# Gathering tokens for two expert pairs with the token rows stationary, and expert weights in half-buffer transfers

**Profiler page.** The page is one execution under the profiler, slowest core; times in us unless marked ns, Lnnn a source line. Parts: engine busy times, 40 slices in busy tenths (PEclk is TensorE's granted clock), DMA queues, the critical chain, the costliest instruction groups (busy, mean ns, idle before and its releaser), DMA issues.

```text
span 1135.1 us, 18395 instructions
## 1 busy us (share of the span) xinstructions
PE 1088.0 (96%) x7746; PEld 763.2 (67%) x7746; DVE 514.0 (45%) x1043; ACT 408.9 (36%) x765; POOL 20.8 (2%) x20
## 2 busy tenths in 40 slices
PE   7999999999999999999899999999999899999996
PEld 6998898988854444444389979888896544444442
DVE  5675765467662111111267667654584711111113
ACT  5457564546212111111244566544471211111112
POOL 0001000000000000000000010000010000000000
PEclk9999999999998999999989999999999999999998
DMA  8641622325597999999926325422257979999993
GB/s 283 225 152 44 223 76 77 144 79 178 193 387 299 425 427 426 425 428 427 414 80 220 134 62 183 143 79 76 75 187 288 387 301 428 426 429 427 426 427 161
DMA packets 63416, 291.55 MB, mean 257 GB/s; under 512 B 3773, under 2 KB 7141, under 8 KB 42341
## 3 DMA queue, kind: packets, MB, share of 16 engines
q1 hardware_dynamic: 62240, 286.01, 63.4%
q10 hardware_dynamic: 1093, 4.34, 1.0%
HBM read 289.29 MB, written 1.05 MB: 256 GB/s over the span
## 4 chain that ended last, share of the span: by engine, by line
PE 91%; DVE 3%; issue 2%; ACT 2%; DMA 1%; POOL 1%; POOLq 0%; SPq 0%; ACTq 0%; DVEq 0%
PE bank L1084 20%; PE bank L642 10%; PE bank L653 10%; PE bank L1124 10%; PE bank L657 10%; PE bank L953 5%; PE bank L600 5%; PE bank L775 3%; PE bank L594 2%; PE bank L1003 2%; PE bank L1058 1%; PE bank L803 1%; PE bank L1004 1%; PE bank L1059 1%; PE bank L802 1%
## 5 line engine op out<-in xcount | busy, mean ns | idle before, releaser
L657 PE MATMUL bank<-xh,W_lo 128*128 128x256 f32 x1008 | 147.2, 286 | 0.0
L657 PEld LDWEIGHTS bank<-xh,W_lo 128*128 128x128 f32 x1008 | 133.4, 194 | 0.1
L1084 PE MATMUL bank<-gdn_body,mv 128*64 128x512 f32 x384 | 126.2, 593 | 0.0
L1644 DVE TENSOR_TENSOR W_lo<-W,w_hi 128x1024 fp32r<-128x1024 f32 (+1 forms) x96 | 93.8, 991 | 10.4 <-ACT w_hi L1235 9.3
L1644 DVE TENSOR_TENSOR W_lo<-W,hi_front 128x1024 fp32r<-128x1024 f32 x62 | 74.2, 1223 | 53.0 <-ACT hi_front L1235 51.8
L1084 PE MATMUL bank<-W,mv 128*64 128x512 f32 x288 | 97.8, 592 | 0.0
L2087 DVE SCALAR_TENSOR_TENSOR zs<-bank,slot_w,zs 128x512 f32<-128x512 f32 x16 | 12.0, 751 | 183.9 <-PE bank L1084 183.9
L642 PE MATMUL bank<-xh,w_hi 128*128 128x256 f32 x576 | 90.0, 292 | 3.4 <-ACT w_hi L1235 3.4
L1235 ACT ACTIVATE w_hi<-W 128x1024 fp32r<-128x1024 f32 (+1 forms) x96 | 79.6, 838 | 22.1 <-PE bank L653 20.2
L653 PE MATMUL bank<-xl,w_hi 128*128 128x256 f32 x576 | 85.4, 284 | 1.5 <-POOL xl L2179 1.5
L1084 PEld LDWEIGHTS bank<-gdn_body,mv 128*64 128x64 f32 x384 | 39.5, 137 | 63.4 <-issue 62.1
(11 more groups left out here) (315 smaller groups left out, 1718.6 us busy)
## 6 DMA issues: line engine op xcount, KB each, us to landing
W<-in_w_in SPq DMA_DIRECT2D x22, 2048.0 KB, 8.6
gdn_body<-in_w_gate SPq DMA_DIRECT2D x12, 2048.0 KB, 15.0
gdn_body<-in_w_up SPq DMA_DIRECT2D x12, 2048.0 KB, 18.3
W<-in_w_down SPq DMA_DIRECT2D x12, 2048.0 KB, 21.9
gdn_body<-in_w_down SPq DMA_DIRECT2D x12, 2048.0 KB, 20.6
W<-in_w_gate SPq DMA_DIRECT2D x10, 2048.0 KB, 18.5
W<-in_w_up SPq DMA_DIRECT2D x8, 2048.0 KB, 18.1
W<-in_w_branch SPq DMA_DIRECT2D x6, 2048.0 KB, 8.5
```

The costliest lines, as they stand in the source:

```text
L657: mm = pe.matmul(o, lo[:, k, :], a_hi[:, k, :], start=False, stop=k == w_rows(j) - 1)
L1084: mm = pe.matmul(o[CAP * odd:CAP * odd + CAP, :], xgT[:, k, CAP * odd:CAP * odd + CAP], w[odd][:, k, :], start=k == 0, stop=k == DK - 1)
L1644: dve.tensor_tensor(lo_half(i), piece_of_w(i), hi_half(i).bitcast(F32), ALU.subtract).then_inc(ev["lo_made"], 1)
```

**Starting point.**

- median of 3 runs: 1137.16 us (1136.54 to 1137.88)
- profiled execution, own time: 1136.91 us
- its span: 1135.1 us
- TensorE (PE) busy: 1088.0 us, 96%
- VectorE (DVE) busy: 514.0 us, 45%
- ScalarE (ACT) busy: 408.9 us, 36%
- DMA rate in the six slices of the page from 369 to 539 us: 425 to 428 GB/s, after 299 in the slice before them
- TensorE's waits for expert weights in the first stage: 0.8 us, one, for an up weight
- read from HBM: 289.29 MB
- granted TensorE clock, mean: 0.98

**Computes.**

```python
def grouped_moe(x, router_w, router_bias, w_gate, w_up, w_down):
    ...   # scores -> best group of 4 experts -> top 2 in it -> comb (T x 16, two entries per token)
    y = jnp.zeros_like(xt)
    for e in range(N_EXPERTS):
        h = jax.nn.silu(xt @ w_gate[e]) * (xt @ w_up[e])
        y = y + comb[:, e:e + 1] * (h @ w_down[e])
...
for l in range(DEPTH):
    ...   # token mixing
    y = grouped_moe(x, router_w, router_bias, exp_w_gate[l], exp_w_up[l], exp_w_down[l])
    x = layer_norm(DN_ALPHA * x + y, ln2_g[l], ln2_b[l])
```

**Modification.**

- The gather has blocks of 128 columns of x (high and low) stationary and the one-hot of four experts (256 columns) moving; what comes out is transposed already. It is done once for two pairs, half of it ahead of HT of each odd pair and half behind it. `xg`, its copy and the eight transposes are gone; the copies of the gathered blocks are shared between ScalarE and VectorE.
- The high and low parts of x are stored in block order when they are made.
- The residual of tile 1, first half, moves from ahead of the first gate to behind the first up; the scatter of even pairs is split, half ahead of HT and half behind it, and the slots of the next odd pair stand behind HT.
- Each weight comes in two transfers of 1 MB, one for each half of its buffer, and each half is given back singly: the first half after half of the group's matmuls.
- Banks of PSUM are assigned anew.

```diff
--- before.py
+++ after.py
@@ -68,8 +68,11 @@
 N_ALL = 9
 ROUND = (3, 4, 5, 6, 0, 1, 2, 7, 8)
 MOE_SLOT = [ROUND[u % N_ALL] for u in range(6 * PAIRS)]
-USED = [MOE_SLOT[:u].count(s) + (PRE // NSLOT if s < NSLOT else 0) for u, s in enumerate(MOE_SLOT)]
-USES = [MOE_SLOT.count(s) + (PRE // NSLOT if s < NSLOT else 0) for s in range(N_ALL)]
+FRONT_USES = [PRE // NSLOT if s < NSLOT else 0 for s in range(N_ALL)]
+TURN_OF = [MOE_SLOT[:u].count(s) for u, s in enumerate(MOE_SLOT)]
+USES = [MOE_SLOT.count(s) * 2 + FRONT_USES[s] for s in range(N_ALL)]
+HALVES = [(u + odd, half) for u in range(0, 6 * PAIRS, 2)
+          for odd, half in (((0, 0), (1, 0), (0, 1), (1, 1)) if TURN_OF[u] else ((0, 0), (0, 1), (1, 0), (1, 1)))]
 J_UQ, J_UKV, J_GATE, J_BR, J_OUT = 8, 9, 10, 16, 19
 N_FRONT = 8
 
@@ -207,16 +210,18 @@
 NBANK = 8
 
 
-FIXED = [("rp1", 2), ("rq", 3), ("XGA0", 0), ("XGB0", 1), ("XTA0", 0), ("XTB0", 1), ("SC0", 1)] + [(f"Y{i}", 4 + i) for i in range(4)]
+FIXED = [("XB00", 0), ("XB01", 1), ("XA00", 2), ("XA01", 3), ("rp1", 6), ("rq", 7), ("SC0", 0)] + [(f"Y{i}", 4 + i) for i in range(4)]
 for _i in range(PAIRS):
-    _a, _b, _c, _d = ((2, 3, 0, 1), (0, 1, 3, 2))[_i % 2]
+    _a, _b = ((2, 3), (0, 1))[_i % 2]
     FIXED += [(f"G{_i}", _a), (f"U{_i}", _b)]
     if _i + 1 < PAIRS:
-        FIXED += [(f"SC{_i + 1}", _a), (f"XGA{_i + 1}", _c), (f"XGB{_i + 1}", _d)]
-    FIXED += [(f"HT{_i}", _a)]
-    if _i + 1 < PAIRS:
-        FIXED += [(f"XTA{_i + 1}", _c), (f"XTB{_i + 1}", _d)]
-    FIXED += [(f"DA{_i}", _b), (f"DB{_i}", _a)]
+        FIXED += [(f"SC{_i + 1}", 0)]
+    if _i % 2 and _i + 1 < PAIRS:
+        FIXED += [(f"XA{_i // 2 + 1}{_j}", 2 + _j) for _j in range(2)]
+    FIXED += [(f"HT{_i}", 1)]
+    if _i % 2 and _i + 1 < PAIRS:
+        FIXED += [(f"XB{_i // 2 + 1}{_j}", 2 + _j) for _j in range(2)]
+    FIXED += [(f"DA{_i}", _a), (f"DB{_i}", _b)]
 BANK_ORDER = FRONT + MIX + BACK
 BANK, BEFORE = {}, [0] * NBANK
 for _i, (_name, _b) in enumerate([(_n, _i % NBANK) for _i, _n in enumerate(BANK_ORDER)] + FIXED):
@@ -350,12 +355,11 @@
         res = fq[:, :, :].rearrange("p (t a) c -> p t (a c)", t=TT)
         lnp, lnp_out = [x[:, :, :].rearrange("p (t a) c -> p t (a c)", t=TT) for x in (fk, mk)]
 
-        xg = o_mla[:, :, :].rearrange("p a b -> p (a b)")
-        xgT = mv[:, :, :].rearrange("p a (b c) -> p (a b) c", c=P)
+        xgT = [o_mla, mv[:, :, :].rearrange("p t (a c) -> p (t a) c", c=T)]
         hs, hh = [zs[:, 2 * i:2 * i + 2, :].rearrange("p a b -> p (a b)") for i in range(2)]
         hT_pair = pt[:, :, :].rearrange("p a b -> p (a b)")[:, 0:512]
         scat = onehot[:, 0:512].rearrange("p (q c) -> p q c", q=2)
-        G = onehot[:, 512:768].rearrange("p (t c) -> p t c", t=TT)
+        G = onehot[:, 512:1024].rearrange("p (t c) -> p t c", t=TT)
         xt_hi = w_hi[:, :, :, :].rearrange("p t k n -> p t (k n)")
         xt_lo = xl[:, :, :].rearrange("p (t k) n -> p t (k n)", t=TT)
         dense_s, dense_h = [mq[:, 4 * i:4 * i + 4, :].rearrange("p (t a) c -> p t (a c)", t=TT) for i in range(2)]
@@ -547,25 +551,25 @@
 
                 sp.wait_ge(gdn_mem_free, l + 1)
                 sp.sem_inc(gdn_mem_seen, 1)
-                for u, s in enumerate(MOE_SLOT):
-                    i, part = u // 6, u % 6
+                for u, half in HALVES:
+                    s, i, part, n = MOE_SLOT[u], u // 6, u % 6, TURN_OF[u]
                     if part < 4:
-                        src = (w_gate if part < 2 else w_up)[bass.ds(l * E + 2 * i + part % 2, 1), :, :]
-                        src = src.rearrange("e (h p k) n -> p (e h) (k n)", p=P, k=4)
+                        src = (w_gate if part < 2 else w_up)[bass.ds(l * E + 2 * i + part % 2, 1), 512 * half:512 * half + 512, :]
+                        src = src.rearrange("e (p k) n -> p e (k n)", p=P)
                     else:
                         src = w_down[bass.ds(l * E + 2 * i + part % 2, 1), :, :].rearrange("e (p k) n -> p e (k n)", p=P)
+                        src = src[:, :, 2048 * half:2048 * half + 2048]
                     if s < NSLOT:
-                        sp.wait_ge(w_free[s], l * USES[s] + (USED[u] + 1))
-                    elif USED[u]:
-                        sp.wait_ge(w_free[s], l * USES[s] + USED[u])
-                    elif s == 7:
+                        sp.wait_ge(w_free[s], l * USES[s] + FRONT_USES[s] + (2 * n + half if n else 1))
+                    elif n:
+                        sp.wait_ge(w_free[s], l * USES[s] + (2 * n - 1 + half))
+                    elif s == 7 and half == 0:
                         arrived(sp, "wo1_1")
                         sp.sem_inc(gdn_mem_seen, 1)
-                    elif s == 8:
+                    elif s == 8 and half == 0:
                         sp.wait_ge(ev["x_mixed"], since("x_mixed") + 4)
                         sp.sem_inc(gdn_mem_seen, 1)
-                    dst = slot_mem(s, 1, DK * F) if part >= 4 else slot_mem(s, 2, 4 * F)
-                    sp.dma_start(dst, src).then_inc(w_loaded[s], 16)
+                    sp.dma_start(slot_mem(s, 2, 4 * F)[:, half:half + 1, :], src).then_inc(w_loaded[s], 16)
 
                 if l + 1 < L:
                     for j in range(NSLOT):
@@ -997,18 +1001,22 @@
                 turn_h(3, (J_OUT + 1) % NSLOT)
                 route(1, 1)
 
-                def gather_tile(o, t, half):
-
-                    c = slice(512 * half, 512 * half + 512)
-                    pe.matmul(o[:, :], G[:, t, :], xt_hi[:, t, c], start=t == 0, stop=False, skip_group_check=True)
-                    return pe.matmul(o[:, :], G[:, t, :], xt_lo[:, t, c], start=False, stop=t == TT - 1, skip_group_check=True)
-
-                def gather(names):
-
-                    for half, (o, done) in enumerate(names):
-                        for t in range(TT):
-                            mm = gather_tile(o, t, half)
-                        mm.then_inc(done, 1)
+                def gather_block(o, j, b, t, start, stop):
+
+                    for part, xs in enumerate((xt_hi, xt_lo)):
+                        mm = pe.matmul(o[:, j * T:(j + 1) * T], xs[:, t, b * P:(b + 1) * P], G[:, t, :],
+                                       start=start and part == 0, stop=stop and part == 1, skip_group_check=True)
+                    return mm
+
+                def gather(q, half):
+
+                    for i in range(2):
+                        name = f"X{'AB'[half]}{q}{i}"
+                        o = claim(pe, name)
+                        for j in range(2):
+                            for t in range(TT):
+                                mm = gather_block(o, j, 4 * half + 2 * i + j, t, t == 0, t == TT - 1)
+                        mm.then_inc(full(name), 1)
 
                 def residual(t, half):
                     o = claim(pe, f"Y{2 * t + half}") if (t, half) != (1, 1) else bank[BANK["Y3"][0]]
@@ -1018,9 +1026,10 @@
 
                 pe.wait_ge(ev["g_first"], since("g_first") + 1)
                 pe.wait_ge(ev["xt_lo_made"], since("xt_lo_made") + 1)
-                first = [claim(pe, f"XG{c}0") for c in "AB"]
-                for half in range(2):
-                    gather_tile(first[half], 0, half)
+                for name, b in (("XB00", 4), ("XB01", 6), ("XA01", 2), ("XA00", 0)):
+                    o = claim(pe, name)
+                    for j in range(2):
+                        gather_block(o, j, b + j, 0, j == 0, False)
                 residual(0, 0)
                 residual(0, 1)
                 o = claim(pe, "rp1")
@@ -1030,26 +1039,24 @@
                 o = claim(pe, "rq")
                 group(o[:, 0:E], [(ones, mask[0]), (ones, mask[1])]).then_inc(full("rq"), 1)
 
-                def turn_gathered(o, half):
-                    for c in range(4):
-                        mm = turn(o[:, c * P:(c + 1) * P], xg[:, 512 * half + c * P:512 * half + (c + 1) * P])
-                    return mm
-
-                def slots(o):
-
+                def slots(i):
+
+                    pe.wait_ge(ev["g_made"], since("g_made") + (i + 1))
+                    o = claim(pe, f"SC{i}")
+                    first = P * (i % 2)
                     for t in range(TT):
-                        turn(o[:, t * P:(t + 1) * P], G[:, t, :].bitcast(F32))
+                        turn(o[:, t * P:(t + 1) * P], G[:, t, first:first + P].bitcast(F32))
                     for odd in range(2):
                         r = CAP * odd
                         for t in range(TT):
-                            mm = pe.matmul(o[r:r + CAP, T:T + 2], G[:, t, r:r + CAP].bitcast(F32), comb_pair[:, t, odd, :],
+                            mm = pe.matmul(o[r:r + CAP, T:T + 2], G[:, t, first + r:first + r + CAP].bitcast(F32), comb_pair[:, t, odd, :],
                                            start=t == 0, stop=t == TT - 1, skip_group_check=True)
-                    return mm
-
-                def scatter(i):
+                    mm.then_inc(full(f"SC{i}"), 1)
+
```

(157 more changed lines are left out.)

**Effect.** Change in run time: +0.33%.

The kernel became slower: 1140.42 us (median of 8 runs, 1139.36 to 1142.12) beside 1137.05 us (8 runs, 1135.83 to 1137.88), a ratio of 1.0033 with a 95% interval of 1.0023 to 1.0042. The profiled execution has a span of 1138.9 us.

What follows compares the result with a forecast made beforehand. TensorE and the DMA weight stream, both nearly full, were taken to bound the expert stage; the smaller gain (TensorE about 6 us, DMA 6.5 us), 6 to 7 us per layer, gives 13 us over two layers: 1124 us, range 1118 to 1133 us.

Steps and rivals of the forecast that it cites:

- the earlier first gate: Start of the expert stage: first gate begins near 346.7 us, 3.2 us earlier, as the chain from 345.21 to 349.94 falls away.
- the gain given to the stream of weights: DMA, 349 to 360 us: half buffers come back near 350.5 instead of 357 us, 6.5 us earlier per layer.
- TensorE's gather for two pairs becomes 2.0 us shorter: TensorE, expert stage: 32 matmuls of 256 columns take 4.2 us in place of 2 x 3.1 us.
- The waits for VectorE of 0.5 us in each even pair: TensorE, even pairs: about 0.5 us of added wait each, where only half a scatter covers VectorE.
- TensorE has about 6 us less per layer: TensorE, expert stage: shorter gathers and earlier gate, less the moved residual and VectorE waits, net about 6 us per layer.
- The residual that moved there: TensorE, behind the first gate: the residual comes back between the matmuls and costs 1.9 us.
- the hole at the start: Weight stream, 349 to 360 us: DMA share 0.33, so 7.4 us idle, because buffers come back only when U0 starts.
- the rate holds with transfers of 1 MB: DMA weight stream: packets stay at 8 KB, so 427 GB/s is kept; a finer transfer may cost something.
- the strongest way to slower that the forecast named: Weight stream: 1 MB transfers lower the rate by 5%, 9.6 us longer per layer, about 1143 us; slower given 0.04.
- the smaller of the two gains counts: Expert stage: of TensorE's and DMA's gains the smaller decides, 6 to 7 us per layer, 13 us for two layers.

**Why the prediction was wrong.**

The forecast was 1124 us, 13 us faster; measured was 1140.4 us, 3.4 us slower. Two steps failed and decide the outcome: the earlier first gate, whose path had a new cost that the sum did not hold, and the gain given to the stream of weights.

The main cause of the slowdown is that new cost: the changed kernel makes the high and low parts of x in block order, reading every fourth element from SBUF. ScalarE's copy of 1024 columns takes 2.05 instead of 1.06 us, VectorE's 2.00 instead of 1.23 us, and VectorE's of 512 columns behind them 1.07 instead of 0.69 us. They stand in series ahead of the router's last steps and of the first gather. With these two copies put back to the order of x and all else of the change kept, the kernel took 1134.0 us and beat the kernel before (1136.5 us beside it), 5.8 us better than the changed kernel did against its own (1140.4 beside 1137.05 us). With the two copies put alone into the kernel before, it took 1143.7 us instead of 1137.6 us, 6.2 us more. Two ways of measuring agree on about 3 us per layer. The Trainium skill, "Advanced Engine Details and Errata", section "Memory Cachelines", bears on it: SBUF serves lines of 16 bytes, and an access that goes to another line each time pays. Every fourth float32 is such a pattern, and the trace agrees, with 1.9 times the time on ScalarE and 1.6 times on VectorE; no other stride was run.

The strided copies are the smaller part of the miss, about 6 of 16 us. Without them the change was still worth 2.4 us and not 13. The other 10 us are the gain of 6.5 us per layer that the forecast gave to the stream of weights: without the strided copies the two stages became 1.8 and 1.5 us shorter.

Step by step:

- That TensorE's gather for two pairs becomes 2.0 us shorter was right: two pairs take 51.64 instead of 53.62 us. The waits for VectorE of 0.5 us in each even pair did not show; TensorE waited for nothing between 395 and 472 us.
- That the first gate would start 3.2 us earlier failed: it started at 349.83 us, before at 349.94 us. Without the strided copies it starts 2.3 to 2.5 us earlier in the stage. The step saw that the chain behind the last gather got shorter, and not that the copies ahead of it, on the same path, got longer.
- That TensorE has about 6 us less per layer came out near, but partly by luck. With the later weight transfers cut to three quarters and all else of the change in place, the stages took 244.9 and 245.2 us, before 251.8 and 251.3 us. None of that is the 3.2 us ahead of the first gate, which started 0.1 and 1.0 us later in the stage. Behind the first gate 7.0 us went away in both layers, where the forecast's terms (6 us, less the residual and the waits) leave some 2 to 3 us. The terms left out that the second pair's gather, too, now lies ahead of the first gate: before, seven gathers of 3.1 us with their transposes stood behind it, and now three of about 4.0 us (2.11 and 1.91 us in two parts), 9.7 us less and not 6. The residual that moved there took 1.12 us and not 1.9, and the gate itself some 1.3 us more, its first half at a lower clock.
- TensorE could not use that gain. With full transfers it ran 4.7 us ahead by the fifth pair, and gave all of it back, and 0.9 us more, in waits for weights in the last three; with the shorter transfers the kernel took 1124.7 us beside 1137.6 us before.
- That the stream of weights would gain 6.5 us per layer by filling the hole at the start failed, in start and in size. The first returned half let the queue go on at 355.50 us, forecast 350.5, before 358.67. Of these 5 us, 3.1 us are the late gate and 1.2 us its first half at a lower clock, which took 4.79 where 3.6 is full speed; and the return hangs on the fifth of the gate's eight steps, not on the fourth. Without the strided copies the queue restarted 5.5 to 5.9 us earlier than before in the stage, close to the forecast, and still the stage ended only 1.5 to 1.8 us earlier. So the stream kept little of its early restart. SyncE's queue (SP), which issues the loads, shows where some of it goes in the changed kernel (start us, time, transfers; the names in front of the arrow are those of the buffers):

```profile
355.50 4.51 SPq L572 DMA_DIRECT2D gdn_body<-in_w_up  x2
360.06 7.32 SPq L572 DMA_DIRECT2D gdn_body<-in_w_down  x4
367.42 0.43 SPq L572 DMA_DIRECT2D gate_lo<-in_w_gate  x1
374.28 0.33 SPq L572 DMA_DIRECT2D W<-in_w_gate  x1
```

  The first 1 MB, about 2.4 us of transfer, is followed by the second only when the up group starts, some 4 us later; and at 367.42 the queue, which works in order, stands until 374.28 for half of a down buffer, while half of `gate_lo` is free behind it (362 GB/s from 370 to 380 us, before 418). A down buffer's first half comes back later than half of the group's matmuls: the release stands behind the seventh of its eight steps, and the group runs from 368.03 to 375.1 us. With the halves asked for buffer by buffer that stretch was at 424 GB/s and the last up weights were used 1.9 us earlier in the stage (240.7 against 242.6 us), but the matmuls behind one wait of 2.67 us ran at a lower clock, and the kernel took 1141.4 us. The loads alone, in the old kernel, shortened the stage by 0.5 to 1.0 us and left the time at 1136.8 us beside 1136.5 us. Without the strided copies the stream did gain, but less than it restarted earlier. From 27 to 97 us into the first stage, the kernel before first, it moved 375 instead of 357 GB/s, 1.26 MB more, or about 3.0 us at 427 GB/s:

```profile
329.86:399.86 70.00, 66.12 (x320) 30.96 (x320) 21.53 (x72) 12.58 (x26) 0.00 (x0) 0.95 0.87 357
```

```profile
328.09:398.09 70.00, 66.75 (x348) 32.33 (x348) 20.48 (x68) 11.89 (x25) 0.00 (x0) 0.98 0.93 375
```

  Why 3.0 us of transfer became 1.8 us at the end of the stage was not tried and stays open.
- That the rate holds with transfers of 1 MB was right: 426 GB/s against 427 between 400 and 500 us, with twice as many transfers. Its reason was only in part: packets do not all stay at 8 KB, as a down weight had 16 KB in one piece for each partition before and has 8 KB now (106.37 MB in 13565 packets from 300 to 566 us before, 106.15 MB in 16269 now), and that cost no rate either. The Trainium skill, "DMA: Bandwidth & Descriptors", section "Anatomy of one DMA — SWDGE (gpsimd) path", calls the semaphore's own write essentially free on this chip. It speaks of transfers issued from GpSimd, and these come from SyncE; this rate agrees. So the strongest way to slower that the forecast named, a rate 5% lower, did not come; the slowdown came from a place that it had not looked at.
- That the smaller of the two gains counts was the right rule. The stream is the one that ends last, and the strided copies turned its gain into a loss: the stage took 1.2 and 1.5 us longer than before, where without them it took 1.8 and 1.5 us less.

The two stages hold 2.7 of the 3.8 us between the two profiled spans. About 1 us more lies between the last down group of the first layer and the first expert load of the second (309.8 against 308.9 us); all five kernels with the new gather had 309.6 to 310.6 us there, the three with the old one 308.7 to 309.2 us. The clock explains it at most in part: from 20 to 25 us behind the last down group the changed kernel had a granted clock of 0.50 (25 matmuls), before 0.60 (29); but with the short transfers it was 0.68 (32), and there the stretch took 310.5 us. The cause stays open.

**What to carry to other kernels.**

When a change removes a reordering step, look where the reordering went: a strided copy that moves onto a path that was contiguous is a cost of its own, and its present row, with a stride of one, does not price it. Where a stream of transfers and an engine both run near full, find which of the two ends last and ask of every saving whether that one gets shorter; a cheap test is to cut the bytes and keep all the rest. Here, giving buffers back sooner was worth only the bytes that it handed over until the next return, and the queue, which works in order, lost part of them again at the next buffer that wasn't free. When work moves ahead of a stage, count again how often it is still done inside.

**What the runs showed of the hardware that was not expected.**

- A stride of 16 bytes doubles ScalarE's time from SBUF (1057 to 2052 ns for 1024 columns) and not from PSUM: the old copy of the gathered rows reads every fourth element of a bank and takes 0.60 us for 512 columns, as the contiguous copy of the transposed product does. The two in the kernel before, strided first:

```profile
L1518 ACT ACTIVATE o_mla<-bank 128x512 f32<-128x512 f32 x14 | 8.4, 599 | 6.9 <-PE bank L1004 6.9
L1532 ACT ACTIVATE pt<-bank 128x512 f32<-128x512 f32 x8 | 4.8, 594 | 9.7 <-PE bank L600 9.7
```

- One wait of 2.67 us in TensorE's otherwise full stream, with the halves asked for in order, was followed by steps of 0.59 to 0.86 us instead of 0.43 us from 544.46 to 548.30 us, which cost 1.7 us more; the granted clock from 545 to 549 us was 0.61. The new gather with the old loads shows the same behind a wait of 2.66 us, with four steps of 0.84 to 0.86 us. In the changed kernel two waits of 0.3 and 1.3 us for the same weights, with two matmul instructions between them, were not followed by any.
